# Two row blocks of a blocked triangular inverse, moved from one shared PSUM bank to a bank each

## What was changed

Before, part 0 (z and u) of a tile's products lay in the first PSUM bank of its set, part 1 (t and the first transpose) in the second, and both chunks shared the bank, on different partitions. Now the bank is chosen by the chunk, and the part chooses the columns in the bank. An operation of VectorE or ScalarE that reads such a product over 128 partitions is split in two over 64 partitions each, one for each bank. The last level was split on VectorE already. The matmuls are the same, in the same order.

```diff
-        def chunk_ps(set_, part, r=slice(0, P)):
-            return v3(ps[r, 2 * set_ + part, part * GH * CHUNK:(part + 1) * GH * CHUNK], GH)
+        def chunk_ps(set_, c, part):
+            r = BLOCKS[c]
+            return v3(ps[r, 2 * set_ + c, part * GH * CHUNK:(part + 1) * GH * CHUNK], GH)
...
                 if kind == "level_z":
                     act.wait_ge(prep_sem("mm", t), prep_count("mm", t, f"z{l}"))
-                    s.activation(b["zp"], chunk_ps(t % SETS, 0), ACT.Copy).then_inc(prep_sem("act", t), 1)
+                    for c, r in enumerate(BLOCKS):
+                        last = s.activation(b["zp"][r], chunk_ps(t % SETS, c, 0), ACT.Copy)
+                    last.then_inc(prep_sem("act", t), 1)
...
                 if kind == "head_c":
                     dve.wait_ge(prep_sem("mm", t), prep_count("mm", t, "turn"))
-                    v.tensor_tensor(b["u"], hp(identp), chunk_ps(t % SETS, 1), ALU.subtract).then_inc(prep_sem("dve", t), 1)
+                    for c, r in enumerate(BLOCKS):
+                        last = v.tensor_tensor(b["u"][r], hp(identp, r), chunk_ps(t % SETS, c, 1), ALU.subtract)
+                    last.then_inc(prep_sem("dve", t), 1)
                 if kind == "level_tu":
                     dve.wait_ge(prep_sem("mm", t), prep_count("mm", t, f"u{l}"))
                     if l < 5:
                         if l == 1:
                             dve.wait_ge(prep_sem("pool", t), prep_count("pool", t, "t0"))
-                        v.tensor_tensor(b["t"], b["t"], chunk_ps(t % SETS, 1), ALU.subtract).then_inc(prep_sem("dve", t), 1)
-                        v.tensor_tensor(b["u"], b["u"], chunk_ps(t % SETS, 0), ALU.subtract).then_inc(prep_sem("dve", t), 1)
-                    else:
-                        if t >= SETS:
-                            dve.wait_ge(prep_sem("mm", t - SETS), prep_count("mm", t - SETS, "kct"))
-                        for r in BLOCKS:
-                            last = v.tensor_tensor(b["uf"][r, :, r], b["u"][r], chunk_ps(t % SETS, 0, r), ALU.subtract)
+                        for c, r in enumerate(BLOCKS):
+                            last = v.tensor_tensor(b["t"][r], b["t"][r], chunk_ps(t % SETS, c, 1), ALU.subtract)
                         last.then_inc(prep_sem("dve", t), 1)
+                    if l == 5 and t >= SETS:
+                        dve.wait_ge(prep_sem("mm", t - SETS), prep_count("mm", t - SETS, "kct"))
+                    for c, r in enumerate(BLOCKS):
+                        last = v.tensor_tensor(b["uf"][r, :, r] if l == 5 else b["u"][r], b["u"][r], chunk_ps(t % SETS, c, 0),
+                                               ALU.subtract)
+                    last.then_inc(prep_sem("dve", t), 1)
...
                 def blocks(part, lhs, rhs, what):
                     for h in range(GH):
-                        for r in BLOCKS:
-                            last = mm(chunk_ps(t % SETS, part, r)[:, h, :], lhs[r, h, :], rhs[r, h, :], start=True, stop=True)
+                        for c, r in enumerate(BLOCKS):
+                            last = mm(chunk_ps(t % SETS, c, part)[:, h, :], lhs[r, h, :], rhs[r, h, :], start=True, stop=True)
                     last.then_inc(prep_sem("mm", t), 1)
```

## What the kernel has to compute

```python
def gated_delta_net(q, k, v, z, a, b, a_log, dt_bias, gdn_norm):
    H, Dh, C = GDN_HEADS, GDN_HEAD_DIM, CHUNK          # 4, 128, 64
    ...
    gcum = jnp.cumsum(per_head(g), axis=-1)
    diff = gcum[..., :, None] - gcum[..., None, :]
    decay_incl = jnp.exp(jnp.where(incl, diff, -jnp.inf))
    decay_strict = jnp.where(strict, decay_incl, 0.0)
    kb = kh * beta[..., None]
    m = jnp.einsum('bhncd,bhnjd->bhncj', kb, kh) * decay_strict
    lhs = jnp.eye(C, dtype=f32) + m
    rhs = jnp.concatenate([vh * beta[..., None], kb * jnp.exp(gcum)[..., None]], axis=-1)
    sol = lax.linalg.triangular_solve(lhs, rhs, left_side=True, lower=True)
    ...
    def step(state, inp):
        qd, kc, val, ai, kd, gl = inp
        v_new = val - jnp.einsum('bhcd,bhde->bhce', kc, state)
        o = jnp.einsum('bhcd,bhde->bhce', qd, state) + jnp.einsum('bhcj,bhje->bhce', ai, v_new)
        state = state * jnp.exp(gl)[..., None, None] + jnp.einsum('bhcd,bhce->bhde', kd, v_new)
        return state, o
```

## The kernel as it stood

| | |
|---|---|
| time, median of 3 runs | 2615.33 us (2612.43 to 2618.43) |
| profiled execution, its own time | 2618.43 us |
| its span in the trace | 2616.7 us |
| TensorE busy | 92% of the span |
| VectorE busy | 70% |
| ScalarE busy | 41% |
| GpSimd busy | 28% |
| stage of the change, 1700 to 1750 us: TensorE / VectorE / ScalarE / GpSimd busy | 44.6 / 32.5 / 19.5 / 14.6 us of 50 |
| granted TensorE clock in that stretch | 1.00 |

### Profiler output for the unedited kernel

How to read it: one execution, slowest core, us unless ns; L and a number is a source line. 1 busy time by engine, 2 the same in 40 slices (tenths; PEclk the granted TensorE clock), 3 DMA queues, 4 the chain that set the end, 5 groups by cost and what they waited for, 6 DMA issues and landing times.

```text
span 2616.7 us, 35014 instructions
## 1 busy us (share of the span) xinstructions
PE 2405.8 (92%) x13848; PEld 1916.5 (73%) x13848; DVE 1825.9 (70%) x2431; ACT 1076.6 (41%) x1616; POOL 720.0 (28%) x737
## 2 busy tenths in 40 slices
PE   3988968869999999999999999898799999999998
PEld 3966823557778787888886668677687878888887
DVE  5358988884588798877865783465327688777775
ACT  5135378743343334443343441233224334444433
POOL 1432277505555111111032223334162320000000
PEclk8999979989999999999999999899799999999999
DMA  6200154224223634555422110000231344555442
GB/s 232 73 17 17 41 156 116 88 65 137 73 65 113 220 127 168 177 177 187 139 89 75 38 40 25 2 2 26 93 92 57 117 173 154 193 177 177 169 145 81
DMA packets 173849, 282.19 MB, mean 108 GB/s; under 512 B 13407, under 2 KB 86900, under 8 KB 173686
## 3 DMA queue, kind: packets, MB, share of 16 engines
q1 hardware_dynamic: 159184, 255.38, 30.4%
q10 hardware_dynamic: 14502, 24.58, 2.6%
HBM read 252.52 MB, written 27.33 MB: 107 GB/s over the span
## 4 chain that ended last, share of the span: by engine, by line
PE 38%; DVE 7%; issue 2%; ACT 2%; POOL 1%; ACTq 0%; DVEq 0%; POOLq 0%
PE ps L2884 10%; PE ps L2873 9%; PE ps L2572 2%; PE ps L2587 2%; PE ps L2574 2%; PE ps L2573 2%; PE ps L2589 2%; PE ps L2588 2%; PE ps L3052 2%; DVE yt L2400 2%; DVE yt L2389 1%; PE ps L3116 1%; PE ps L3107 1%; PE ps L3110 1%; PE ps L3026 0%
## 5 line engine op out<-in xcount | busy, mean ns | idle before, releaser
L1447 ACT ACTIVATE w_hi<-raw 128x1024 fp32r<-128x1024 f32 x198 | 209.0, 1057 | 365.7 <-DVE raw L2120 160.5
L2103 DVE TENSOR_TENSOR w_lo<-raw,w_hi 128x1024 fp32r<-128x1024 f32 x198 | 258.9, 1308 | 126.4 <-ACT w_hi L1447 126.1
L2884 PE MATMUL ps<-w_hi,us_hi 128*128 128x512 f32 x784 | 308.8, 394 | 17.4 <-DVE u_f L2129 10.0
L2884 PE MATMUL ps<-w_lo,us_hi 128*128 128x512 f32 x784 | 307.8, 393 | 0.0
L2884 PE MATMUL ps<-w_hi,us_lo 128*128 128x512 f32 x784 | 307.5, 392 | 0.0
L2572 PE MATMUL ps<-h_hi,w_hi 128*128 128x512 f32 x704 | 286.5, 407 | 8.8 <-issue 4.3
L2573 PE MATMUL ps<-h_lo,w_hi 128*128 128x512 f32 x704 | 276.6, 393 | 0.0
L2574 PE MATMUL ps<-h_hi,w_lo 128*128 128x512 f32 x704 | 276.4, 393 | 0.0
L2153 DVE TENSOR_TENSOR x<-x,ps 128x512 f32<-128x512 f32 x392 | 247.8, 680 | 0.0
L2587 PE MATMUL ps<-w_hi,h_hi 128*128 128x512 f32 (+2 forms) x512 | 184.2, 360 | 18.8 <-DVE h_lo L2513 7.3
L1012 POOL TENSOR_TENSOR raw<-raw,gate 128x1024 f32<-128x1024 f32 x32 | 93.5, 2945 | 377.3 <-DMA raw<-in_w_down_dram 377.3
(11 more groups left out here) (472 smaller groups left out, 5273.0 us busy)
## 6 DMA issues: line engine op xcount, KB each, us to landing
h_all<-h_t SPq DMA_DIRECT2D x96, 512.0 KB, 5.6
h_extra<-h_t SPq DMA_DIRECT2D x96, 512.0 KB, 6.8
raw<-in_w_up_dram SPq DMA_DIRECT2D x64, 512.0 KB, 3.9
raw<-in_w_down_dram SPq DMA_DIRECT2D x64, 512.0 KB, 5.9
raw<-in_w_ada_dram SPq DMA_DIRECT2D x48, 512.0 KB, 4.4
raw<-in_w_in_dram SPq DMA_DIRECT2D x32, 512.0 KB, 3.8
raw<-in_w_out_dram SPq DMA_DIRECT2D x32, 512.0 KB, 3.8
h_t<-ht_hi ACTq DMA_DIRECT2D x32, 256.0 KB, 2.3
```

What stands on the lines that cost most here:

```text
L1447: s.activation(w_hi[:, slot, :], raw[:, r, :], ACT.Copy).then_inc(sem("w_hi_done"), 1)
L2103: v.tensor_tensor(w_lo[:, slot, :], raw[:, r, :], w_hi[:, slot, :].bitcast(F32), ALU.subtract).then_inc(sem("split_done"), 1)
L2884: last = mm(ps[:, b, :], l[:, c, tok], r, start=(fresh and c == 0 and n == 0), stop=(c == 1 and n == 2), skip_group_check=True)
```

## Timing with the edit

The edit cost 0.87% of the run time.

The changed kernel takes 2639.8 us against 2618.43 us (medians of 5 runs each, taken together), a ratio of 1.0087 with a 95% interval of 1.0074 to 1.0099: about 21 us slower. The span of the profiled execution grew from 2616.7 to 2639.8 us.

A forecast was written before the change was run, and what follows sets the result against it. A stage of about 190 us is bound by TensorE, VectorE and ScalarE waiting for each other, none full. 1.6 us over 8 tiles, 13 us, filling adding a little, absorbed waits taking a little: 12 us slower, 2627 us, range 2616 to 2637.

The forecast's parts named there:

- the filling: Filling of the pipeline in the 190 us stage: may add a little to the 13 us, no size of its own.
- the direct cost per tile: Added operations on the path where TensorE, VectorE and ScalarE wait for each other: 1.6 us a tile over 8 tiles, 13 us.
- ScalarE's part: ScalarE's run from its z copies to the table load gating the next step: two more copies, 0.8 us a tile.
- VectorE's part: TensorE's wait for VectorE's ait, behind a t and a u subtraction: two more operations, 0.83 us a tile.
- the other splits: Remaining added operations of the nine on VectorE and five on ScalarE per tile: fall into idle time.
- the rival: A bank each lets both chunks' matmuls overlap: 120 groups of 0.68 us halved, 20 us back, about 2608 us; chance 0.13.

## Afterwards

### Why the prediction was wrong

The prediction said 12 us slower, the direction that was measured, with 2627 us in a range up to 2637; the kernel took 2639.8 us, 21 us more than before. The main cause of the loss is the one it named: operations on half the partitions take as long as on all, so each split adds one (417 ns for half of t, 419 ns for the whole), in part to a path on which TensorE, VectorE and ScalarE wait for each other. With the reads split and both chunks left in their shared bank the kernel lost as much (ratio 1.0094) as with the whole change (1.0087). What failed is the sum: it had no term for TensorE's clock, and its terms for the filling and for the direct cost per tile were too small. In the traces the stage grew by 24.8 us: 10.3 us in five periods at 2.06 us, 6.4 us in four falls of the clock, 9.55 us in the filling of the pipeline, less 1.47 us in the draining.

**The filling of the pipeline.** The prediction counted 1.6 us for each of 8 tiles and let the filling "add a little". The steady part of the stage is five periods, one per tile; ahead of it come some 53 us in which the first tiles have little beside them. At the start of the filling every copy of ScalarE and every subtraction of VectorE in a level of the inverse is on the path: a level went from 4.52 to 5.87 us, and the filling from 53.21 to 62.76 us, 9.55 us, which is more than a third of the stage's 24.8 us. With ScalarE's copies alone split it grew by 1.8 us, with VectorE's reads alone by 5.8 us; the 1.9 us left over come only with both. Their cause stays open. The granted clock of that stretch averages 0.81 where it was 0.84, but that is at most a small part of it: with the same reads split and both chunks in the shared bank it averaged 0.84 again, and the filling took 62.22 us.

**The clock, which the prediction left at its level.** The kernel before ran its steady part at a granted clock of 1.00, the level of 2.4 GHz. TensorE has two long waits for VectorE in each period. With the splits, the one ahead of the turn, the transpose with which a tile's inverse begins, is 1.99 us instead of 0.89 us, and the one for the subtractions of the last level 1.99 us instead of 1.40 us. In four of five periods the clock falls to 1.2 GHz behind the wait ahead of the turn: the eight records of one product take 1.91 us for 1.04 us, and the period is 27.4 us instead of the 25.8 us of the one in which the clock fell behind the other wait. Adding matmuls that nothing reads into the two waits kept the clock at 1.00 and gave periods of 25.73 us, with the same splits. So the fall costs 1.6 us in each of four periods, 6.4 us in all. The length of the one wait does not decide it alone: with VectorE's reads alone split the same 1.99 us, with 1.52 us in the other wait, ended in a fall in only two periods of five. Nor does every fall cost as much: behind the other wait it cost 0.4 us with ScalarE's copies alone split, and nothing where VectorE's halves were put in another order (25.60 to 25.62 us with and without a fall). The Trainium skill, "TensorE: Matmul & The Clock Gate", "HAM oscillation — how this bites in real kernels", describes waits that put the clock back to its lower level tile after tile; the trace agrees in four of five periods, here with waits for VectorE, with 1.00 granted from 1768 to 1770 us and 0.50 from 1772 to 1774 us.

**The direct cost per period.** Predicted 1.6 us a tile, measured 2.06 us. ScalarE's part was right: two more copies make 0.85 us for the 0.8 expected. VectorE's part is 1.21 us for the 0.83 expected. The prediction took an operation's record, 0.42 us, for what it costs. But a t and a u over all partitions started 0.33 us apart, the second before the first had ended, and took 0.66 us together; four halves start 0.44 us apart, none before its neighbour has ended, and take 1.75 us. That is 1.09 us; the remaining 0.12 us stands ahead of the last level's subtraction for u, whose first half now starts 0.72 us behind the start of the operation before it, where it was 0.60 us. With the halves ordered so that neighbours on the same partitions follow each other twice, they take 1.54 us and overlap within the pairs. The Trainium skill, "VectorE: DVE Perf Modes", "Two Vector instructions with no wait between them", says that an instruction which starts in another group of partitions than the last read or write is held until every earlier one has finished. The traces agree, with 0.33 us for the same partitions and 0.44 us for others; by that rule the last level's u is held as well, since the last read of PSUM ahead of it now lies on the upper partitions.

**What held.** That the other splits fall into idle time in the steady part: without the fall behind the turn a period grew by 2.06 us, of which 0.85 us lie between ScalarE's copies of z and its table load, one per tile, and 1.21 us between that load and the turn, and each half of the change done alone gave its own part. And the rival, that a bank for each chunk would let their matmuls overlap, did not come: the 16 records took 0.68 us in both layouts, so the shared bank did not slow them. That they overlapped already is argued, from 42 ns for a record of 64 columns where one of 128 columns took 145 ns, and not shown. The Trainium skill, "PSUM — Partial Sum Buffer", "PSUM bank collisions raise a hardware error", says of two engines that they can access one bank at the same time in different quarters of its partitions, and of two writes of TensorE that different row tiles cannot. The two chunks use different rows of the array and different quarters of the partitions, and the traces show no price of the shared bank, 0.68 us in both layouts.

### What to carry to other kernels

Splitting a vector operation by partitions doubled its price here, and somewhat more than that where the halves alternate, since neighbours on different partitions did not overlap (0.66 us for two whole operations, 1.75 us for their four halves): price it by the distance of starts in the trace, not by the length of a record. In a software pipeline, price an added operation in the filling apart from the steady part, since there more of the chain is exposed (9.55 us here, where a steady period took 2.06 us more). And where a change lengthens a wait of TensorE by a microsecond, add a term for the clock: read the granted clock behind that wait and what the next matmuls would take at half of it, and ask whether other engines wait for these matmuls: a fall cost 1.6 us in one place and nothing in another.

### What the runs showed of the hardware that was not expected

A wait of TensorE that grew from 0.89 to 1.99 us was followed by half the granted clock in four of five periods, and work that nothing reads made these periods shorter: 40 more records of matmuls in the waits, 1.68 us less. Where neighbours on VectorE start on the same partitions, the second started about 0.1 us before the record of the first ended (0.33 us apart, records of 0.41 us); on different partitions it did not (0.44 us apart).
